# Rotary embedding on GpSimd: products of both halves at once

## The chip, the cores and the metric

The kernel runs as one program on 8 cores of one Trainium2 chip. The metric is the device time of the slowest core in microseconds; before the change the median of three runs is 2610.75 us (2610.69 to 2613.71).

## What is computed

One inference step of a 2-layer hybrid decoder, on 4 prompts of 4096 tokens and 128 samples of 4 tokens. Each layer normalises its input, projects it into two head groups (a sliding-window attention with 8 query heads, 2 key heads of 64 dims and a partial rotary embedding; and an HGRN2 gated linear recurrence), projects back and adds the residual, and then runs a squared-ReLU MLP of width 4096. The part that the change touches is the rotation of the first 16 dims of every query and key head:

```python
def partial_rotary(x, pos):
    half = ROT_DIM // 2                      # 8
    ...
    x1 = xf[..., :half]
    x2 = xf[..., half:ROT_DIM]
    out = concatenate([x1 * cos - x2 * sin, x2 * cos + x1 * sin, xf[..., ROT_DIM:]], axis=-1)
```

## The kernel before

Each core works through a list of tiles of 128 tokens (64 in a sample tile). Parts 0 and 1 are the first layer's prompt tiles (21 and 11), with one sample tile between them; part 2 has 21 stripped tiles (kind K) that only carry the recurrent state through layer 2, part 3 has 11 full tiles of layer 2, and a second sample tile ends the mixer work. 45 tiles rotate queries (43 prompt tiles and 2 sample tiles), and 46 rotate keys: the same 45 and the last stripped tile, whose keys the first tile of part 3 needs.

A planner in Python writes one order of steps before anything is built; every engine walks through that order and emits its own instructions with semaphore waits, so the order on each engine's queue is fixed. The mixer steps of a tile (`FORDER`: STATS, HT0, HT1, P1, P0, P3, QT, P2, ...) are interleaved with steps of the MLP of earlier tiles and of the attention of the tile before. The costs in the planner's tables (`PACE`, `RATE`) are constants and don't depend on what GpSimd runs.

The way of the queries in one tile:

- P0 on TensorE (line 1006) projects 512 query columns into a PSUM bank `FB`. ScalarE copies them scaled into `qa`, an f32 tile in SBUF (line 1278; `qa` and `cl` are slices of the tile `ft`). TensorE goes on with P3, the next projection, meanwhile.
- GpSimd (POOL) rotates `qa` in place and casts it to the bf16 tile `qab` (`rotary`, lines 1804 to 1819). It emits this at step P1 of the list, its own queue being in order. The four intermediate products lie in `cl`, a scratch slice that is free at this time.
- QT on TensorE (the helper's line 1011) waits for `qab` and transposes it into an `FB` bank; ScalarE and VectorE (lines 1363 and 1586) copy the result to `qT`. P2, the next projection, stands behind QT on TensorE's queue.

The way of the keys is the same with `ka` (2 heads, a slice of `kv`), `kab` and step KT, which comes some ten steps later in the tile. In part 2, the last stripped tile has KT directly behind its projection of keys and values.

On GpSimd the four products (lines 1810 to 1813) are followed by a wait for GpSimd's own instructions, the difference and the sum (1815, 1816), another such wait, and the cast (1819). For queries each product has 8 heads x 8 dims = 64 columns, for keys 2 x 8 = 16. Behind the rotation of the keys GpSimd's queue holds the copy of the values (1918), the gate arithmetic of the recurrence (1925 to 1952), the gathers of the next tile's input (2023) and the weight transfers with a cast (1895).

Of the kernel before, what the change touches and what calls it, by code (L numbers as in the profile page):

```python
# [9 lines left out]
ALU = mybir.AluOpType  # L10
# [93 lines left out]
def bc(ap, axis, shape):  # L104
    return ap.unsqueeze(axis).broadcast_to(shape)
# [625 lines left out]
def build_program():  # L731
# [71 lines left out]
    with ExitStack() as es:  # L803
# [42 lines left out]
        qa, e1, qh, fg, kk, cl = FT  # L846
# [71 lines left out]
        def before(t, n=1):  # L918

            return mixed[t['g'] - n] if t['g'] >= n else None  # L920

        def kv_before(t):

            if t['kind'] == 'K':
                return mixed[NA + NM]
            return tiles[t['k'] - 1] if t['k'] and tiles[t['k'] - 1]['kind'] == 'K' else before(t)
# [858 lines left out]
        def pool_program(en):  # L1785
            e = en.e

            def own(ins):
                ins.then_inc(pool_own.h, pool_own.up())
# [14 lines left out]
            def rotary(src, nh, cos_ap, sin_ap, dst, perm):  # L1804
                x1_ = src[:, :, 0:8]
                x2_ = src[:, :, 8:16]
                cb = bc(cos_ap, 1, [128, nh, 8])
                sn = bc(sin_ap, 1, [128, nh, 8])
                r0, r1, r2, r3 = [cl[:, q * 64:q * 64 + nh * 8].rearrange("p (h d) -> p h d", h=nh) for q in range(4)]
                own(e.tensor_tensor(out=r0, in0=x1_, in1=cb, op=ALU.mult))  # L1810
                own(e.tensor_tensor(out=r1, in0=x2_, in1=sn, op=ALU.mult))
                own(e.tensor_tensor(out=r2, in0=x2_, in1=cb, op=ALU.mult))
                own(e.tensor_tensor(out=r3, in0=x1_, in1=sn, op=ALU.mult))
                en.wait_own()
                own(e.tensor_tensor(out=x1_, in0=r0, in1=r1, op=ALU.subtract))
                own(e.tensor_tensor(out=x2_, in0=r2, in1=r3, op=ALU.add))
                en.wait_own()
                sv = src.rearrange("p (g j) d -> p g j d", g=2) if perm else src.rearrange("p h d -> p (h d)")
                return e.tensor_copy(out=dst, in_=sv)
# [9 lines left out]
            for s in steps:  # L1829
# [66 lines left out]
                elif kd_ == 'P1':  # L1896
                    p = before(t)
# [5 lines left out]
                    en.wait_ge(fb_done[t['p0'] % 2], t['p0'])  # L1903
                    ca_, sa_ = cos_sin(t)
                    rotary(qa.rearrange("p (h d) -> p h d", h=8), 8, ca_, sa_, qab[:].rearrange("p j g d -> p g j d"), True).then_inc(qab_rdy.h, qab_rdy.up(t['k']))
                elif kd_ in ('P2', 'KP1'):
                    p = kv_before(t)
# [5 lines left out]
                    if kd_ == 'KP1':  # L1913
                        en.wait_ge(bb_full, (2, tiles[t['k'] - 1]['kb']))
                    rotary(ka, 2, ca_, sa_, kab[:], False).then_inc(kab_rdy.h, kab_rdy.up(t['k']))
                    en.wait_ge(pv_part, kv_score(t))
                    en.wait_ge(pinit, 'z')
# [13 lines left out]
                elif kd_ == 'G5':  # L1931
# [3 lines left out]
                    p = before(t, 2)  # L1935
                    if p is not None:
                        en.wait_ge(bb_done[2], p['bo'])
                    e.tensor_tensor(out=gate[par][:].rearrange("p (h d) -> p h d", h=4), in0=qa.rearrange("p (h d) -> p h d", h=4),  # L1938
                                    in1=bc(onb[:], 1, [128, 4, 128]), op=ALU.mult).then_inc(gate_rdy.h, gate_rdy.up(t['k']))
                elif kd_ == 'CA':  # L1940
                    p = before(t)
# [5 lines left out]
                elif kd_ == 'BG':  # L1947
                    p = before(t, 2)
# [4 lines left out]
                elif kd_ == 'QE':  # L1953
                    p = before(t)
                    if p is not None:
                        en.wait_ge(bb_full, (2, p['bo']) if not p['smp'] else (0, p['sb'][0]))
                        if p['smp']:
                            en.wait_ge(fence2, p['k'])
                            p = before(p)
# [38 lines left out]
                elif kd_ == 'KM':  # L1998
                    e1p, kkp, fgp = k_tiles(t)
                    par = t['par']  # L2000
                    p = tiles[t['k'] - 2]
# [6 lines left out]
                elif kd_ == 'LX':  # L2008
                    xt = xtile(t)
                    if t['gather']:  # L2010
                        p = tiles[t['xfree']]
# [328 lines left out]
```

## Time and profile before

| | |
|---|---|
| median of three runs | 2610.75 us (2610.69 to 2613.71) |
| the profiled execution | 2619.84 us, its slowest core 2618.8 us |
| spans of the eight cores in it | 2596.0 to 2618.8 us |
| mean granted TensorE clock | 0.976 to 0.983 of full speed |

The profile is of core 3. It lists busy time per engine, a chain of work followed back from the last instruction, groups of instructions by source line, and who waited for whom. PE is TensorE, DVE is VectorE, ACT is ScalarE, POOL is GpSimd. The tile `qab` is written only by line 1819, so a wait of "PE FB L1011" for "POOL qab L1819" is the transpose of the queries waiting for the end of the rotation. Spans on POOL are rough; distances between starts of neighbouring instructions are the safer reading.

### The profile page before, as it was taken

Reading aid. Unit: us, or ns where it says so; the run is one execution under the profiler, and the core shown is the slowest. Engines: PE = TensorE matmul, PEld = TensorE weight load, DVE = VectorE, ACT = ScalarE, POOL = GpSimd, SP = SyncE. Lnnn points to the kernel's source line nnn. Section 1 sums busy time; section 2 is a strip of 40 time slices with the busy share of each in tenths; the row PEclk is TensorE's granted clock in tenths of the full one; section 3 lists DMA queues with packets and bytes.
Section 4 is the critical chain, followed back from the end, with each engine's and each line's share of the span. In section 5 each row is a group of like instructions: output and inputs, shape, how many; then the busy total and the mean of one; then the engine's idle time right before and its main releaser. Section 6 shows DMA issues by size and latency. Waiting matters only on the chain.

```text
span 2618.8 us, 53577 instructions; the slowest of 8 cores (2596.0 to 2618.8 us)
## 1 busy us (share of the span) xinstructions
PE 2416.6 (92%) x16251; PEld 1408.6 (54%) x16251; DVE 1543.9 (59%) x3346; ACT 1286.5 (49%) x3140; POOL 674.8 (26%) x1204
## 2 busy tenths in 40 slices
PE   3789999998999999996999999989899889999998
PEld 1356666565565555553655555545555445555454
DVE  1456766564666576564666665555456656677656
ACT  2465655554555433553555534454356766633312
POOL 3332222222223100432242303222233433310000
PEclk8899999999999999998999999999999999999999
DMA  9977479798777875698667772273223622255632
GB/s 166 136 131 188 144 192 205 168 201 165 153 152 165 197 228 194 136 217 164 141 155 176 182 247 86 88 236 111 66 69 117 194 73 81 77 138 170 194 98 100
DMA packets 167747, 399.50 MB, mean 153 GB/s; under 512 B 66736, under 2 KB 102752, under 8 KB 153056
## 3 DMA queue, kind: packets, MB, share of 16 engines
q1 hardware_dynamic: 144368, 306.38, 37.0%
q0 software_dynamic: 23104, 89.70, 24.4%
q8 instruction: 142, 2.33, 0.4%
q14 instruction: 133, 1.09, 0.2%
HBM read 395.15 MB, written 144.70 MB: 206 GB/s over the span
## 4 chain that ended last, share of the span: by engine, by line
PE 73%; DMA 12%; ACT 5%; issue 4%; DVE 4%; POOL 2%; SPq 0%; ACTq 0%; DVEq 0%; POOLq 0%
PE MB L1245 20%; PE MB L1253 19%; PE FB L1006 16%; DMA wu<-w_ub 6%; PE BB L1152 5%; DMA w_in_sb<-w_in 2%; PE FB L1027 1%; DMA pair<-xacc 1%; PE FB L1051 1%; PE MB L1036 1%; PE BB L1011 1%; PE FB L1063 1%; PE BB L1117 1%; PE FB L1057 1%; DVE xacc L1783 1%
## 5 line engine op out<-in xcount | busy, mean ns | idle before, releaser
L1245 PE MATMUL MB<-hTm,wu 128*128 128x384 bf16 (+4 forms) x4608 | 705.5, 298 | 46.5 <-DMA wu<-w_ub 32.1
L1253 PE MATMUL MB<-wd,uT 128*128 128x512 bf16 (+1 forms) x2880 | 724.8, 381 | 10.7 <-DVE xacc L1783 8.8
L1783 DVE SCALAR_TENSOR_TENSOR xacc<-MB,r2t,xacc 128x512 f32<-128x512 f32 (+1 forms) x720 | 533.2, 747 | 147.6 <-PE MB L1253 132.4
L1006 PE MATMUL FB<-w_in_sb,hT 128*128 128x512 bf16 (+1 forms) x2504 | 561.7, 370 | 37.6 <-DMA w_in_sb<-w_in 29.1
L1245 PEld LDWEIGHTS MB<-hTm,wu 128*128 128x128 bf16 x4608 | 421.0, 98 | 262.4 <-issue 64.2
L1511 ACT ACTIVATE uT<-MB 128x384 bf16<-128x384 f32 (+4 forms) x576 | 244.7, 427 | 529.2 <-PE MB L1245 526.0
L1775 DVE TENSOR_TENSOR uT<-uT 128x384 bf16<-128x384 bf16 (+4 forms) x576 | 220.1, 383 | 465.6 <-ACT uT L1511 462.4
L1253 PEld LDWEIGHTS MB<-wd,uT 128*128 128x128 bf16 (+1 forms) x2880 | 268.2, 99 | 269.3 <-issue 33.9
L1006 PEld LDWEIGHTS FB<-w_in_sb,hT 128*128 128x128 bf16 x2504 | 244.6, 99 | 278.7 <-issue 58.9
L1152 PE MATMUL BB<-w_o_sb,tq 128*128 128x512 bf16 x720 | 172.0, 387 | 3.5 <-ACT tq L1435 3.5
L1810 POOL TENSOR_TENSOR ft<-ft,cosp 128x64 f32<-128x64 f32 x43 | 13.6, 317 | 564.1 <-ACT ft L1278 537.8
L1152 PEld LDWEIGHTS BB<-w_o_sb,tq 128*128 128x128 bf16 x720 | 70.5, 99 | 85.7 <-issue 13.5
L1946 POOL TENSOR_TENSOR ke<-ft 128x512 bf16<-128x512 f32 x45 | 57.5, 1278 | 227.2 <-ACT ft L1383 220.7
L1432 ACT ACTIVATE pT<-BB 128x512 bf16<-128x512 f32 x170 | 100.4, 592 | 15.4 <-PE BB L1117 11.4
L1938 POOL TENSOR_TENSOR gate<-ft,onb 128x512 bf16<-128x512 f32 x45 | 57.9, 1288 | 191.9 <-DVE ft L1579 191.8
L1283 ACT ACTIVATE ft<-FB,sstat 128x512 f32<-128x512 f32 x90 | 61.8, 687 | 74.6 <-PE FB L1006 74.2
L1929 POOL TENSOR_TENSOR ft<-ft 128x512 f32<-128x512 f32 x44 | 55.8, 1269 | 148.2 <-DVE ft L1601 61.0
L1568 DVE TENSOR_TENSOR hT<-FB,gT 128x512 bf16<-128x512 f32 x132 | 89.8, 685 | 3.9 <-PE FB L1027 3.6
L1027 PE MATMUL FB<-identf,X 128*128 128x128 f32 x528 | 82.1, 282 | 8.4 <-DVE X L1749 3.3
L1925 POOL TENSOR_SCALAR ft<-ft 128x512 f32<-128x512 f32 x66 | 40.8, 618 | 174.4 <-ACT ft L1471 174.3
L1263 ACT ACTIVATE junk<-X 128x1024 bf16<-128x1024 f32 (+1 forms) x39 | 41.1, 1055 | 78.5 <-DVE X L1679 78.5
L1027 PEld LDWEIGHTS FB<-identf,X 128*128 128x128 f32 x528 | 66.1, 147 | 25.1 <-issue 10.3
(217 smaller groups left out, 3228.6 us busy)
## 6 DMA issues: line engine op xcount, KB each, us to landing
wu<-w_ub SPq DMA_DIRECT2D x136, 512.0 KB, 5.1
wd<-w_db SPq DMA_DIRECT2D x68, 1024.0 KB, 6.6
w_ub<-w_up POOLq DMA_DIRECT2D x40, 512.0 KB, 12.9
w_db<-w_dn POOLq DMA_DIRECT2D x20, 1024.0 KB, 21.5
xp<-X SPq DMA_DIRECT2D x39, 512.0 KB, 8.0
xacc<-xp SPq DMA_DIRECT2D x33, 512.0 KB, 6.4
pair<-xacc SPq DMA_DIRECT2D x32, 512.0 KB, 6.9
X<-pair SPq DMA_DIRECT2D x22, 512.0 KB, 4.9
```

Of the source, the lines that this page charges most:

```text
L1006: ins = e.matmul(FB[fb % 2][:, 0:c1 - c0], lhsT=hT[:, kc, :], rhs=w_in_sb[gi][:, kc, :], start=(kc == 0), stop=(kc == 7))
L1027: ins = e.transpose(FB[fb % 2][:, j * 128:j * 128 + 128], xtile(t)[:, kc * 128:(kc + 1) * 128], identf[:])
L1152: ins = e.matmul(BB[b_][:], lhsT=mixT[:, kc, :], rhs=w_o_sb[:, kc, half * 512:(half + 1) * 512], start=(kc == 0), stop=(kc == 7))
L1245: ins = e.matmul(MB[m % 3][:, 0:ntok], lhsT=wu[:, kc, f0:f0 + 128], rhs=hTm[:, kc, s['c0']:s['c0'] + ntok], start=(kc == 0), stop=(kc == 7))
L1253: ins = e.matmul(MB[m % 3][0:np_, :], lhsT=uT[s['ui']][:, fc, s['off']:s['off'] + np_], rhs=wd[:, fc, half * 512:(half + 1) * 512], start= ...
L1283: own(e.activation(out=e1, in_=FB[fb % 2][:], func=AF.Exp, scale=nrstd))
L1432: e.activation(out=pT[psi][:].rearrange("p h t -> p (h t)"), in_=BB[psi][:], func=AF.Exp, scale=0.125).then_inc(bb_done[psi].h, bb_done[ps ...
L1511: e.activation(out=uT[s['ui']][:, s['fc'], 0:ntok], in_=MB[m % 3][:, 0:ntok], func=AF.Relu).then_inc(mb_done[m % 3].h, mb_done[m % 3].up())
L1568: e.tensor_tensor(out=dst, in0=FB[fb % 2][:].rearrange("p (k t) -> p k t", k=4)[:, :, 0:np_], in1=bc(gT[:, gcol * 8 + half * 4:gcol * 8 + ...
L1775: e.tensor_tensor(out=u_, in0=u_, in1=u_, op=ALU.mult).then_inc(usq_done.h, usq_done.up(un))
L1783: e.scalar_tensor_tensor(out=xh, in0=MB[m % 3][0:np_, :], scalar=r2t[0:np_, t['g']:t['g'] + 1], in1=xh, op0=ALU.mult, op1=ALU.add).then_in ...
L1938: e.tensor_tensor(out=gate[par][:].rearrange("p (h d) -> p h d", h=4), in0=qa.rearrange("p (h d) -> p h d", h=4), in1=bc(onb[:], 1, [128, ...
```

## The change

The four products become two. One multiplies the 16 rotated dims of every head by the cosine row, used for both halves, and one multiplies them by the sine row; the difference and the sum pick their halves out of the two results. The waits, the difference, the sum and the cast stay, as do the scratch space of 256 columns and the place in the queue.

```diff
--- before.py
+++ after.py
@@ -1804,16 +1804,13 @@
             def rotary(src, nh, cos_ap, sin_ap, dst, perm):
                 x1_ = src[:, :, 0:8]
                 x2_ = src[:, :, 8:16]
-                cb = bc(cos_ap, 1, [128, nh, 8])
-                sn = bc(sin_ap, 1, [128, nh, 8])
-                r0, r1, r2, r3 = [cl[:, q * 64:q * 64 + nh * 8].rearrange("p (h d) -> p h d", h=nh) for q in range(4)]
-                own(e.tensor_tensor(out=r0, in0=x1_, in1=cb, op=ALU.mult))
-                own(e.tensor_tensor(out=r1, in0=x2_, in1=sn, op=ALU.mult))
-                own(e.tensor_tensor(out=r2, in0=x2_, in1=cb, op=ALU.mult))
-                own(e.tensor_tensor(out=r3, in0=x1_, in1=sn, op=ALU.mult))
+                xx = src[:, :, 0:16].rearrange("p h (s d) -> p h s d", s=2)
+                xc, xs_ = [cl[:, q * 128:q * 128 + nh * 16].rearrange("p (h s d) -> p h s d", h=nh, s=2) for q in range(2)]
+                own(e.tensor_tensor(out=xc, in0=xx, in1=bc(cos_ap.unsqueeze(1), 1, [128, nh, 2, 8]), op=ALU.mult))
+                own(e.tensor_tensor(out=xs_, in0=xx, in1=bc(sin_ap.unsqueeze(1), 1, [128, nh, 2, 8]), op=ALU.mult))
                 en.wait_own()
-                own(e.tensor_tensor(out=x1_, in0=r0, in1=r1, op=ALU.subtract))
-                own(e.tensor_tensor(out=x2_, in0=r2, in1=r3, op=ALU.add))
+                own(e.tensor_tensor(out=x1_, in0=xc[:, :, 0, :], in1=xs_[:, :, 1, :], op=ALU.subtract))
+                own(e.tensor_tensor(out=x2_, in0=xc[:, :, 1, :], in1=xs_[:, :, 0, :], op=ALU.add))
                 en.wait_own()
                 sv = src.rearrange("p (g j) d -> p g j d", g=2) if perm else src.rearrange("p h d -> p (h d)")
                 return e.tensor_copy(out=dst, in_=sv)
```

## Rows read from the trace of the kernel before

**Rows 1.** The page, busy time of each engine: us, share of the span, instructions

```profile
PE 2416.6 (92%) x16251; PEld 1408.6 (54%) x16251; DVE 1543.9 (59%) x3346; ACT 1286.5 (49%) x3140; POOL 674.8 (26%) x1204
```

**Rows 2.** the page, chain that ended last, shares of the span by engine

```profile
PE 73%; DMA 12%; ACT 5%; issue 4%; DVE 4%; POOL 2%; SPq 0%; ACTq 0%; DVEq 0%; POOLq 0%
```

**Rows 3.** POOL's instructions by line and shape: busy us, mean ns, idle before

```profile
L1929 POOL TENSOR_TENSOR ft<-ft 128x512 f32<-128x512 f32 x44 | 55.8, 1269 | 148.2 <-DVE ft L1601 61.0 <-DVE ft L1599 45.0 <-DVE ft L1604 42.2
...
L1819 POOL CAST qab<-ft 128x512 bf16<-128x512 f32 x45 | 29.0, 645 | 6.3 <-POOL ft L1816 0.4
...
L1810 POOL TENSOR_TENSOR ft<-ft,cosp 128x64 f32<-128x64 f32 x43 | 13.6, 317 | 564.1 <-ACT ft L1278 537.8 <-DMA sinp<-c_sinp 26.3
...
L1811 POOL TENSOR_TENSOR ft<-kv,sinp 128x16 f32<-128x16 f32 x44 | 11.3, 256 | 0.0
```

**Rows 4.** TensorE's waits, whole span: waiter, releaser, us in total, times, longest

```profile
PE MB L1245 <- DMA wu<-w_ub: 32.1, 5, 19.7
...
PE FB L1011 <- POOL qab L1819: 12.0, 12, 2.1
...
PE BB L1101 <- DVE tq L1647: 1.8, 1, 1.8
```

**Rows 5.** TensorE's waits from 0 to 1452 us

```profile
PE MB L1245 <- DMA wu<-w_ub: 31.8, 4, 19.7
...
PE FB L1011 <- POOL qab L1819: 3.7, 4, 1.5
```

**Rows 6.** TensorE's waits from 1452 to 2290 us

```profile
PE FB L1011 <- POOL qab L1819: 8.3, 8, 2.1
...
PE FB L1011 <- POOL kab L1819: 1.9, 1, 1.9
```

**Rows 7.** chain that ended last, in order of time (start us, us), in part 3

```profile
2072.55 0.32 POOL ft L1810
...
2074.78 0.96 POOL qab L1819
...
2075.99 0.38 PE FB L1011 x4
```

**Rows 8.** timeline of the stripped tile's key rotation

```profile
1862.77 0.22 POOL L1810 TENSOR_TENSOR ft<-kv,cosp 128x16 f32<-128x16 f32 x1 [3.26 <-ACT kv L1278]
...
1863.67 0.22 POOL L1815 TENSOR_TENSOR kv<-ft 128x16 f32<-128x16 f32 x1
...
1864.64 0.22 PE L1011 MATMUL FB<-identb,kab 128*128 128x128 bf16 x1 [1.90 <-POOL kab L1819]
```

**Rows 9.** timeline: start us, us, instruction; one query rotation, part 3

```profile
2203.63 0.32 POOL L1810 TENSOR_TENSOR ft<-ft,cosp 128x64 f32<-128x64 f32 x1 [12.20 <-ACT ft L1278]
2203.90 0.32 POOL L1811 TENSOR_TENSOR ft<-ft,sinp 128x64 f32<-128x64 f32 x1
...
2204.46 0.32 POOL L1813 TENSOR_TENSOR ft<-ft,sinp 128x64 f32<-128x64 f32 x1
...
2204.92 0.32 POOL L1815 TENSOR_TENSOR ft<-ft 128x64 f32<-128x64 f32 x1
...
2205.65 0.61 POOL L1819 CAST qab<-ft 128x512 bf16<-128x512 f32 x1
...
2206.51 0.38 PE L1011 MATMUL FB<-identb,qab 128*128 128x128 bf16 x4 [0.40 <-POOL qab L1819]
```

**Rows 10.** timeline around the longest of these waits

```profile
2104.44 0.32 POOL L1816 TENSOR_TENSOR ft<-ft 128x64 f32<-128x64 f32 x1
...
2104.77 0.68 DVE L1647 TENSOR_TENSOR tq<-tq,bg 128x512 bf16<-128x512 bf16 x1
2104.89 1.03 POOL L1819 CAST qab<-ft 128x512 bf16<-128x512 f32 x1
...
2106.17 0.38 PE L1011 MATMUL FB<-identb,qab 128*128 128x128 bf16 x4 [2.12 <-POOL qab L1819]
```

**Rows 11.** POOL by line and shape from 1930 to 2290 us

```profile
L1819 POOL CAST qab<-ft 128x512 bf16<-128x512 f32 x11 | 8.3, 756 | 1.5
```

## Prediction, made before the changed kernel was run

> **What bounds the kernel now.** I read the page's busy times first: TensorE is busy for 92% of the span and POOL, the only engine whose instructions change, for 26% [rows 1]. The chain that ended last gives POOL 2% and TensorE 73% [rows 2]. So POOL's busy time is no price by itself; what counts is where somebody waits for the end of a rotation. Next I read POOL's instructions by line. The first product of a query rotation has 564.1 us of idle time before it, nearly all until ScalarE has written the queries [rows 3]: POOL is ready early, and each rotation begins when its input arrives. A shorter rotation then ends earlier by its full saving, and nothing queued ahead of it can eat that. Last I read TensorE's waits. In 12 of the 45 tiles it stood idle for `qab`, 12.0 us in all, at most 2.1 us [rows 4]; 4 of them lie before 1452 us (3.7 us), 8 behind it (8.3 us), and behind it there is one for `kab`, of 1.9 us [rows 5, 6]. These 13 places are the ones where the change can reach the end. The chain in order of time confirms it for one of them: it runs from the first product through the cast into the transpose of the queries [rows 7].
>
> **What is removed and added.** Queries: four products of 64 columns, 0.317 us each, go; two of 128 columns come. Keys: four of 16 columns go; two of 32 come. The trace has no two-input POOL instruction of 128 or 32 columns, but it has the shape on either side. 512 columns take 1.269 us, 64 take 0.317 [rows 3]: (1.269 - 0.317) / 448 = 2.1 ns per column more. From 16 columns (0.22 us undisturbed [rows 8]) to 64 it is 0.097 / 48 = 2.0 ns. So I estimate 0.317 + 64 x 0.0021 = 0.45 us for 128 columns and 0.22 + 16 x 0.0020 = 0.25 us for 32. The form of the operands changes too: an access with heads, halves and dims instead of heads and dims, the cosine repeated over two axes instead of one. Before, 64 columns in runs of 8 with a repeated cosine lie on the same line as 512 columns in one run, to 0.1 ns per column, so short runs and a repeated operand cost nothing that the rows show; a third axis is shown by no row of products. I bound it from both sides. Below: the wider product costs no more than the narrow one, 0.317. Above: it costs as much as two narrow ones, 0.634. I take 0.45, since the nearest rows on both sides give one straight line.
>
> Now the path. In an undisturbed tile the four products start 0.28 us apart (2203.63, 2203.90, ..., 2204.46), 0.04 us less than one lasts, and the difference starts 0.46 us after the last product's start: 1.29 us from the first product to the difference [rows 9]. After the change: 0.45 - 0.04 = 0.41 us to the second product, then 0.46 + (0.45 - 0.317) = 0.60 us to the difference, 1.01 us in all. A query rotation ends 0.28 us earlier. For keys: 0.90 us before [rows 8], which is three distances of 0.22 - 0.04 = 0.18 us and a last step of 0.36; after, 0.21 + 0.36 + 0.03 = 0.60 us, so 0.30 us earlier. By the two bounds a query rotation gains 0.55 us (0.277 + 0.46 = 0.74 us in all) or loses 0.08 us (0.594 + 0.777 = 1.37 us), a key rotation gains 0.36 or loses 0.08.
>
> Off the path: POOL loses 4 x 45 x 0.317 = 57 us of query products and gets 2 x 45 x 0.45 = 41 us; keys go from 4 x 46 x 0.256 = 47 us (their mean of [rows 3], which holds disturbed ones) to about 24 us. That is some 40 of its 674.8 busy us, worth nothing in itself. The difference, the sum and the cast keep their shapes; the halves that they read now lie 16 columns apart instead of 8 (the head's own halves were read 64 apart at the same price), so I cost this at nothing. No wait is added, and nothing is moved past POOL's or SP's queue. The instructions behind a rotation (the copy of the values, the gate arithmetic, a gather, a weight transfer) can start up to 0.3 us sooner. The gate arithmetic waits for VectorE anyway (148.2 us of idle time before line 1929 [rows 3]), so I count nothing for that. The planner's order is unchanged.
>
> **The sum.** In the 32 or 33 tiles in which TensorE doesn't wait, other work hides the rotation and the saving is nothing. In the 12 in which it does, 12 x 0.28 = 3.4 us; the one wait for keys, 0.3 us. Together 3.7 us. Is every wait longer than the saving? The shortest that I looked at is 0.40 us [rows 9], so at 0.28 none is used up; at the bound of 0.55 us five waits, all of 0.4 us like that one, would be, and the total is 5 x 0.40 + 7 x 0.55 + 0.36 = 6.2 us. At the other bound it is 13 x 0.08 = 1.0 us slower. What is late next, where the wait shrinks: still the rotation, by what is left of the wait. Behind the transpose TensorE runs P2, on whose result ScalarE and VectorE then wait, so the shift is handed on. The profiled execution took 2619.84 us, of which 1 us lies around the longest span; it would become 2616.1 us. It is 9.1 us above the median of the runs shown; nothing ties the saving to that excess, so I take the same 3.7 us off the median: 2607.0 us.
>
> **A term left open: collisions with VectorE.** Around the longest wait the cast begins at 2104.89 us, while VectorE's product at line 1647 (both inputs in SBUF) runs from 2104.77 to 2105.45, and the cast takes 1.03 us there [rows 10] instead of the 0.61 of an undisturbed tile [rows 9]. From 1930 to 2290 us the casts of the queries have a mean of 0.756 us over 11 [rows 11]: 11 x (0.756 - 0.61) = 1.6 us too much, four such delays of 0.4 us. If the cast is ready 0.28 us sooner, at 2104.61, it comes ahead of that instruction of VectorE. Then it is not held up, and the rotation ends 0.7 us earlier in those four tiles. VectorE's product would pay 0.4 us; TensorE waits for it once in the whole span, 1.8 us [rows 4]. The Trainium skill states the rule in "SBUF — State Buffer", section "Who interferes with whom": VectorE and GpSimd share a pair of ports, a VectorE instruction with two SBUF inputs contends with a GpSimd instruction that reads SBUF, and whichever issues first holds it to its end. The trace agrees at this place: the cast's 0.42 us too much is near the 0.56 us that line 1647 still had to run.
>
> **Rivals.**
> - *A, the forecast*: 13 places give 3.7 us, the collisions fall as they did or even out: 2607.0 us. For it: the straight line of the durations and POOL's idle time ahead of every rotation. Chance 0.45.
> - *B, the collisions go*: the cast gets ahead of line 1647 in the four tiles of part 3, 4 x 0.4 = 1.6 us more, 5.3 us in all: 2605.4 us. For it: in those tiles the cast comes only 0.12 us behind VectorE's start, less than the saving. Against it: the wait for line 1647 (1.8 us) may be on TensorE's way in one tile, and with other offsets a collision may arise in a tile that has none. Chance 0.25.
> - *C, absorbed*: the early 4 of the 12 waits (4 x 0.28 = 1.1 us) lie before TensorE's waits for weights, 31.8 us in 4 [rows 5], whose end DMA traffic sets; what is won before them is waited away there, and in part 3 another chain catches up in half of the cases. Then 1 to 2 us are left: 2609.2 us. Chance 0.18.
> - *D, slower*: the third axis makes the product dearer. The place is lines 1810 and 1811 of the rotation, in the 13 places and in those tiles where the margin is small. A query rotation breaks even when a product of 128 columns takes d with 2d + 0.10 = 1.29, so 0.59 us; it loses 0.4 us in each of 13 places, 5.2 us in all, at 0.79 us: 2616 us. Against it: the line of the durations. For it: no row shows such an access. Chance 0.12, which includes a schedule that falls unluckily on eight cores whose spans differ by more than this change is worth.
>
> **Range and chances.** 0.2% of 2610.75 us is 5.2 us, about what a measurement of this kernel can tell from no change. The gain at the lower bound of the product and without collisions is 6.2 + 1.6 = 7.8 us: 2603 us. On the other side stand case D's 0.79 us products and the 3 us by which single runs differ; I go to 2615. B is at 5.3 us just beyond the threshold and so splits about evenly between faster and same; with the cheap-product part of A, faster has 0.30. Slower has 0.10 out of D, and same the remaining 0.60.
>
> **What would show it.** Products of 128 columns at 0.45 us, of 32 at 0.25; 1.01 us from the first product to the difference. Wait for `qab` down from 12.0 us by 3.4 (A) or 5 (B), at about 12 places; the mean cast in part 3 at 0.756 us (A) or 0.61 (B). If `qab` waits fall by 3 us or more and the time doesn't, C is right. A product above 0.59 us means D. What would make all of it wrong: a change of more than 8 us either way, which no wait in these rows can pay for and which would have to come from the DMA waits.

## The result, and the profile after

The changed kernel takes 2604.23 us (median of 13 runs) against 2610.69 us for the kernel before in the same comparison (13 runs). The ratio is 0.9971 with a 95% interval of 0.9964 to 0.9979, that is 7.6 us less (5.5 to 9.4 us); the medians alone differ by 6.5 us. The kernel is faster, and by a little more than the 0.2% that the prediction took as the limit of what can be told. In this and the comparisons below a median can hold runs that were disturbed on the chip; the ratios and intervals leave them out.

The page of the changed kernel, busy times and the chain that ended last (before: [rows 1, 2]):

```profile
PE 2401.9 (92%) x15969; PEld 1412.3 (54%) x16251; DVE 1549.0 (60%) x3346; ACT 1286.6 (49%) x3140; POOL 646.6 (25%) x1022
...
PE 78%; DMA 7%; issue 4%; ACT 4%; DVE 4%; POOL 2%; ACTq 0%; DVEq 0%; SPq 0%; POOLq 0%
```

POOL has 182 instructions fewer (two in each of 45 + 46 rotations) and 28 busy us less, where the prediction had some 40; the account of the prediction below says why. The next view is POOL's instructions by line and shape, with busy us, mean ns and the idle time before them (before: [rows 3]):

```profile
L1816 POOL CAST qab<-ft 128x512 bf16<-128x512 f32 x45 | 27.5, 611 | 6.0
...
L1809 POOL TENSOR_TENSOR ft<-ft,cosp 128x128 f32<-128x128 f32 x43 | 19.5, 452 | 578.3 <-ACT ft L1278 549.3 <-DMA sinp<-c_sinp 29.0
...
L1812 POOL TENSOR_TENSOR ft<-ft 128x64 f32<-128x64 f32 x45 | 14.6, 324 | 6.5
...
L1810 POOL TENSOR_TENSOR ft<-kv,sinp 128x32 f32<-128x32 f32 x44 | 12.8, 292 | 0.0
```

A product of 128 columns takes 0.452 us and the estimate was 0.45. A product of 32 takes 0.292 in the mean, disturbed ones included (the same mean was 0.256 for 16 columns), and its undisturbed value is 0.252 to 0.257. So the third axis of the operand costs nothing that can be seen: 128 columns lie on the line of 64 and 512. The cast of the queries has come down from 0.645 to 0.611 us, although nothing in it was changed.

TensorE's waits on the slowest core of the changed kernel, first from 0 to 1452 us, then from 1452 to 2290 us (before: [rows 5, 6]):

```profile
PE MB L1245 <- DMA wu<-w_ub: 20.5, 3, 10.7
...
PE FB L1011 <- POOL qab L1816: 4.8, 3, 2.5
```

```profile
PE FB L1011 <- POOL qab L1816: 4.5, 6, 1.4
...
PE BB L1101 <- DVE tq L1647: 2.2, 1, 2.2
...
PE FB L1011 <- POOL kab L1816: 1.6, 1, 1.6
```

Behind 1452 us the waits for `qab` fell from 8.3 us in 8 to 4.5 us in 6, and the one for `kab` from 1.9 to 1.6 us. All eight cores have the same there: 8.3 us each before, 4.5 or 4.6 us after. The early part is less regular: this core shows 4.8 us, core 3 shows 2.9 and the other six 2.3 or 2.4. The 2.5 us that this core has more are one wait, in a tile in which core 3 had no wait for `qab` before.

The view of waits lists no idle time of 0.15 us or less, and so it makes some waits vanish that only got short. This is a tile of part 3 in the changed kernel whose wait was 0.40 us before [rows 9]:

```profile
2191.24 0.56 PE L1086 MATMUL BB<-tq,KC 128*128 128x32 bf16 x16
2191.91 0.38 PE L1011 MATMUL FB<-identb,qab 128*128 128x128 bf16 x4
```

The instruction before the transposes ends at 2191.24 + 0.56 = 2191.80, and TensorE still stands idle for 0.11 us.

Now the timeline of the changed kernel in the tile that had the longest wait (before: [rows 10]):

```profile
2089.71 0.45 POOL L1809 TENSOR_TENSOR ft<-ft,cosp 128x128 f32<-128x128 f32 x1 [10.76 <-ACT ft L1278]
...
2090.12 0.45 POOL L1810 TENSOR_TENSOR ft<-ft,sinp 128x128 f32<-128x128 f32 x1
...
2090.72 0.32 POOL L1812 TENSOR_TENSOR ft<-ft 128x64 f32<-128x64 f32 x1
...
2091.45 0.61 POOL L1816 CAST qab<-ft 128x512 bf16<-128x512 f32 x1
2091.62 0.98 DVE L1647 TENSOR_TENSOR tq<-tq,bg 128x512 bf16<-128x512 bf16 x1
...
2092.31 0.38 PE L1011 MATMUL FB<-identb,qab 128*128 128x128 bf16 x4 [1.41 <-POOL qab L1816]
```

From the first product to the difference it is 2090.72 - 2089.71 = 1.01 us, as worked out. The cast now starts 0.17 us ahead of VectorE's line 1647 instead of 0.12 us behind it. It takes 0.61 us instead of 1.03, and this time line 1647 takes 0.98 us instead of 0.68. TensorE's wait is 1.41 us instead of 2.12: 0.7 us, of which 0.28 are the rotation and 0.42 the collision. In the other three tiles with a collision the order has turned round in the same way.

### The profile page after: what moved, and what is told of

Read it like the earlier page. It is cut to its first block, busy times and chain, and to the rows that moved or that the text cites. A ratio compares the mean times of both kernels' runs of the same rounds, so it can differ in the third digit from the quotient of the medians.

```text
span 2600.5 us, 53113 instructions; the slowest of 8 cores (2579.1 to 2600.5 us)
## 1 busy us (share of the span) xinstructions
PE 2401.9 (92%) x15969; PEld 1412.3 (54%) x16251; DVE 1549.0 (60%) x3346; ACT 1286.6 (49%) x3140; POOL 646.6 (25%) x1022
## 4 chain that ended last, share of the span: by engine, by line
PE 78%; DMA 7%; issue 4%; ACT 4%; DVE 4%; POOL 2%; ACTq 0%; DVEq 0%; SPq 0%; POOLq 0%
PE MB L1245 21%; PE MB L1253 20%; PE FB L1006 17%; PE BB L1152 6%; DMA wu<-w_ub 3%; DMA w_in_sb<-w_in 2%; PE FB L1051 2%; PE FB L1027 1%; PE MB L1036 1%; PE BB L1011 1%; PE FB L1063 1%; PE BB L1117 1%; PE FB L1057 1%; DMA xp<-X 1%; DVE xacc L1783 1%
## 5 line engine op out<-in xcount | busy, mean ns | idle before, releaser
L1253 PE MATMUL MB<-wd,uT 128*128 128x512 bf16 (+1 forms) x2715 | 693.2, 380 | 19.6 <-DVE xacc L1783 8.2
L1006 PE MATMUL FB<-w_in_sb,hT 128*128 128x512 bf16 (+1 forms) x2410 | 552.1, 371 | 43.2 <-DMA w_in_sb<-w_in 27.1
L1809 POOL TENSOR_TENSOR ft<-ft,cosp 128x128 f32<-128x128 f32 x43 | 19.5, 452 | 578.3 <-ACT ft L1278 549.3
L1679 DVE TENSOR_TENSOR X<-X,BB 128x512 f32<-128x512 f32 x78 | 53.4, 685 | 44.2 <-PE BB L1152 44.0
```

Source lines behind the costliest of these rows:

```text
L1006: ins = e.matmul(FB[fb % 2][:, 0:c1 - c0], lhsT=hT[:, kc, :], rhs=w_in_sb[gi][:, kc, :], start=(kc == 0), stop=(kc == 7))
L1253: ins = e.matmul(MB[m % 3][0:np_, :], lhsT=uT[s['ui']][:, fc, s['off']:s['off'] + np_], rhs=wd[:, fc, half * 512:(half + 1) * 512], start= ...
```

## The experiments

Two theories were set against each other. P (path): the change pays where TensorE waits for the rotated queries, by the shorter rotation and by the collisions that it dissolves. D (DMA): fewer GpSimd instructions help the weight transfers that GpSimd issues, in the first half. D was formed from the two profiles: with the median of the eight cores, ScalarE's 1650th activation (the count is good to one or two; one more or less moves the times by at most 0.5 us) comes 14.6 us sooner in the changed kernel, at 1299.8 instead of 1314.5 us, and only the rest of the difference arises behind it. Since the early part turned out to vary by itself, I also worked out from the start times in each trace how long a core takes from ScalarE's 1650th to its 3000th activation, and give the median of the eight cores as "the late stretch". It holds the end of part 1, part 2, part 3 and the second sample tile. The four tiles with a collision lie in it, and so do 9 of the 13 waits. It is 1091.5 us before the change and 1085.5 after.

### 1. The kernel before once more

No edit.

> The kernel before, unchanged, as one more entry of the comparison. Both theories: ratio to the kernel before within 0.9985 to 1.0015, as nothing differs. Its profile shows how far a profiled execution of the same program can lie from the first one (2619.84 us), and at which point of the program such a difference arises. If the time at which ScalarE reaches its 1650th instruction (1314.5 us as median of the cores in the first profile, 1299.8 after the change) varies by 10 us between two executions of the same program, the early part of the difference between the two profiles is no effect of the change.

Measured: 2611.74 us, ratio 1.0002 (0.9990 to 1.0014). In its profile ScalarE's 1650th activation comes at 1301.0 us, 13.5 us sooner than in the first profile of the same program. TensorE's waits from 0 to 1452 us on the slowest core of this execution, and then two from 1452 to 2290 us:

```profile
PE MB L1245 <- DMA wu<-w_ub: 19.5, 3, 10.2
PE FB L1011 <- POOL qab L1819: 6.9, 5, 3.2
```

```profile
PE FB L1011 <- POOL qab L1819: 8.3, 8, 2.1
...
PE BB L1101 <- DVE tq L1647: 2.2, 1, 2.2
```

The wait for weights is 19.5 us on this core and 18.4 on core 3, which had 31.8 in the first profile [rows 5], without any change of the program. The early wait for `qab` varies too, 6.9 us here and 3.7 there. Behind 1452 us it is the same 8.3 us in 8. So the first profile of the kernel before was slow in its early part, and 13.5 of the 14.6 us between the two profiles arise without the change. Its late stretch is 1091.0 us. The wait for line 1647 (L1101) is 2.2 us here too, and so its 2.2 us after the change, against 1.8 in the first profile [rows 4], cannot be charged to the change.

### 2. Queries alone

```diff
+                if nh == 8:
+                    xx = src[:, :, 0:16].rearrange("p h (s d) -> p h s d", s=2)
...
+                else:
+                    own(e.tensor_tensor(out=r0, in0=x1_, in1=cb, op=ALU.mult))
...
```

> Two products for the queries, four for the keys as before. Theory P (path: the change pays where TensorE waits for the rotated queries, by 0.28 us at 12 places, and by 0.4 us more where the cast no longer runs into VectorE): all but the keys' 0.3 us, ratio about 0.997 to 0.998, casts of the queries at 0.61 us. Theory D (DMA: fewer GpSimd instructions let its weight transfers out earlier, in the first 1300 us): half of the removed instructions are gone, so half of the gain, ratio about 0.9985.

Measured: 2604.45 us, ratio 0.9968 (0.9954 to 0.9982); late stretch 1086.1 us. TensorE's waits from 1452 to 2290 us:

```profile
PE FB L1011 <- POOL qab L1829: 4.6, 6, 1.4
...
PE FB L1011 <- POOL kab L1829: 1.9, 1, 1.9
```

The queries alone give the whole effect within the interval, and the collisions are gone (mean cast 0.609 us). That speaks for P; D had expected half, 0.9985, which is just outside the interval.

### 3. Keys alone

```diff
+                if nh == 2:
+                    xx = src[:, :, 0:16].rearrange("p h (s d) -> p h s d", s=2)
...
+                else:
+                    own(e.tensor_tensor(out=r0, in0=x1_, in1=cb, op=ALU.mult))
...
```

> Two products for the keys, four for the queries as before. Theory P: one place of 0.3 us, ratio 0.9995 to 1.000, casts of the queries held up in part 3 as before. Theory D: half of the removed instructions, half of the gain, ratio about 0.9985.

Measured: 2609.93 us, ratio 0.9986 (0.9969 to 1.0003). The interval holds both expectations, so the time decides nothing. The waits do, over the whole span:

```profile
PE FB L1011 <- POOL qab L1829: 12.3, 12, 2.1
...
PE FB L1011 <- POOL kab L1829: 1.6, 1, 1.6
```

The wait for `kab` has its new length, 1.6 us, and that for `qab` the old one; the casts of the queries have their old mean of 0.645 us, and the late stretch is 1091.4 us. The keys are worth the 0.3 us of their one wait there, which no timing here can resolve.

### 4. The change with its latency given back

```diff
                 own(e.tensor_tensor(out=xs_, in0=xx, ...))
+                if nh == 8:
+                    own(e.tensor_tensor(out=cl[:, 256:320]..., in0=x1_, in1=bc(cos_ap, 1, [128, 8, 8]), op=ALU.mult))
                 en.wait_own()
```

> The changed kernel with one more product of 64 columns (0.28 us, its result unused) behind the two in each query rotation, so that the cast of the queries starts where it did before the change, with 137 GpSimd instructions fewer than before. Theory P: the gain of the queries goes: ratio 0.9985 to 1.000, waits for qab back at about 12 us, and four casts in part 3 at about 1.03 us again. Theory D: three quarters of the gain stay, ratio about 0.998.

Measured: 2611.77 us, ratio 1.0002 (0.9992 to 1.0012), late stretch 1091.0 us. One tile of part 3 in its timeline, and TensorE's wait from 1452 to 2290 us:

```profile
2095.45 0.45 POOL L1809 TENSOR_TENSOR ft<-ft,cosp 128x128 f32<-128x128 f32 x1 [9.48 <-ACT ft L1278]
...
2096.27 0.32 POOL L1812 TENSOR_TENSOR ft<-ft,cosp 128x64 f32<-128x64 f32 x1
...
2097.35 0.68 DVE L1647 TENSOR_TENSOR tq<-tq,bg 128x512 bf16<-128x512 bf16 x1
2097.46 1.04 POOL L1818 CAST qab<-ft 128x512 bf16<-128x512 f32 x1
...
2098.76 0.38 PE L1011 MATMUL FB<-identb,qab 128*128 128x128 bf16 x4 [2.12 <-POOL qab L1818]
```

```profile
PE FB L1011 <- POOL qab L1818: 8.3, 8, 2.1
```

GpSimd has 137 instructions fewer than before the change, and the gain is gone to the last 0.1%. From the first product to the cast it is 2.01 us here, 2104.89 - 2102.86 = 2.03 before. The cast is behind line 1647 again (by 0.11 us) and takes 1.04 us again. The waits are 8.3 us in 8 again. This is the experiment that decides between the two: D had three quarters of the gain left.

### 5. A little of the latency given back

```diff
                 own(e.tensor_tensor(out=xs_, in0=xx, ...))
+                if nh == 8:
+                    own(e.memset(cl[:, 256:257], 0.0))
                 en.wait_own()
```

> The changed kernel with a memset of one column (some 0.1 us) between the two products of the queries and their wait: about half of the saved latency is given back, so the cast comes about 0.15 to 0.2 us earlier than before the change instead of 0.28. It then still starts ahead of VectorE's instruction at line 1647 (which began 0.12 us before the cast in the kernel before). If the collisions are a term of their own, they stay away: casts of part 3 at 0.61 us, waits for qab behind 1452 us near 4.5 + 8 x 0.1 = 5.3 us, ratio about 0.9975. If the gain goes by latency alone, in proportion, the waits are near (8.3 + 4.5) / 2 = 6.4 us and the ratio is 0.9985.

Measured: 2607.05 us, ratio 0.9976 (0.9950 to 1.0003). Both expected ratios lie in the interval. The timeline of one tile of part 3, and the wait:

```profile
2086.69 0.46 POOL L1809 TENSOR_TENSOR ft<-ft,cosp 128x128 f32<-128x128 f32 x1 [10.62 <-ACT ft L1278]
...
2087.50 0.10 POOL L1812 MEMSET ft<- 128x1 f32 x1
...
2088.47 0.61 POOL L1818 CAST qab<-ft 128x512 bf16<-128x512 f32 x1
2088.60 1.03 DVE L1647 TENSOR_TENSOR tq<-tq,bg 128x512 bf16<-128x512 bf16 x1
...
2089.34 0.38 PE L1011 MATMUL FB<-identb,qab 128*128 128x128 bf16 x4 [1.46 <-POOL qab L1818]
```

```profile
PE FB L1011 <- POOL qab L1818: 4.7, 6, 1.5
```

The memset shifted the cast by no more than 0.04 us: 1.78 us from the first product to the cast, 1.74 in the changed kernel. So the edit didn't give back half of the latency, and the 4.7 us of waits decide nothing between the two expectations: the 5.3 and the 6.4 us were worked out for a larger shift. The late stretch is 1085.3 us, as in the changed kernel. What it shows is again the order of the two: the cast starts 0.13 us ahead of line 1647, takes 0.61 us, and line 1647 takes 1.03.

### 6. More latency: two and four products more per query rotation

```diff
                 own(e.tensor_tensor(out=r3, in0=x1_, in1=sn, op=ALU.mult))
+                if nh == 8:
+                    for q in range(2):          # range(4) in the second kernel
+                        own(e.tensor_tensor(out=cl[:, 256 + 64 * (q % 4):320 + 64 * (q % 4)]..., in0=x1_, in1=cb, op=ALU.mult))
```

> The kernel before with two more products of 64 columns in each query rotation, 0.55 us longer. Theory P: 12 x 0.55 = 6.6 us slower plus tiles that join, 6 to 14 us, ratio 1.002 to 1.005; less if the later cast slips behind VectorE's instruction at line 1647 and is no longer held up by it (up to 1.6 us). Theory D: half of four more products, 3.5 us.

> The kernel before with four more products of 64 columns in each query rotation (results unused), 1.1 us longer in 45 tiles. Theory P: at least 12 x 1.1 = 13 us slower, and more, as tiles whose transpose had less than 1.1 us of margin join: 13 to 30 us, ratio 1.005 to 1.011. Theory D: 180 more GpSimd instructions, as many as the change removes, so about the gain mirrored, 7 us, ratio 1.003.

Measured: with two, 2628.65 us, ratio 1.0050 (1.0032 to 1.0068); with four, 2693.97 us and ratio 1.0177 (1.0151 to 1.0203), which is 46 us on 2610.6. The late stretch is 1098.8 and 1112.1 us. TensorE's waits over the whole span, two more and then four more:

```profile
PE FB L1011 <- POOL qab L1822: 26.8, 27, 3.0
```

```profile
PE FB L1011 <- POOL qab L1822: 58.5, 41, 4.1
```

| | latency added | waits for qab | ratio x 2610.6 us |
|---|---|---|---|
| the change | -0.28 us | 9.4 us in 9 | -7.6 us |
| before | 0 | 12.0 us in 12 | 0 |
| two more | +0.55 us | 26.8 us in 27 | +13 us |
| four more | +1.1 us | 58.5 us in 41 | +46 us |

The waits of the slowest core and the time rise together, and faster than the latency: from 12 places to 27 and 41 of 45. (The early part moves the first two rows by some 3 us from one execution to the next: the repeat of the kernel before has 15.2 us in 13 on its slowest core.) Two more came out within P's 6 to 14 us. Four more came out far above its 13 to 30, because I had underrated how many tiles join; D's 7 us is further off still. The collisions change too, which the waits alone don't tell. With two more products the cast begins when line 1647 has ended in three of the four tiles and is held up in one (mean cast 0.616 us on this core), as the expectation had allowed for. With four more it is held up in 16 tiles (mean 0.744 us). So this table is no measure of latency alone.

### 7. A shorter rotation yet

```diff
+                if perm:
+                    gj = lambda v: v.rearrange("p (g j) d -> p g j d", g=2)
+                    own(e.tensor_copy(out=dst[:, :, :, 16:64], in_=gj(src[:, :, 16:64])))
+                    en.wait_own()
+                    own(e.tensor_tensor(out=dst[:, :, :, 0:8], in0=gj(xc[:, :, 0, :]), in1=gj(xs_[:, :, 1, :]), op=ALU.subtract))
+                    return e.tensor_tensor(out=dst[:, :, :, 8:16], in0=gj(xc[:, :, 1, :]), in1=gj(xs_[:, :, 0, :]), op=ALU.add)
                 en.wait_own()
```

> The changed kernel, with the difference and the sum of the queries written straight into the bf16 tile and the cast cut to the 48 other dims of each head and put between the products and their wait. Behind the cast there is no second wait, and the way from the first product to the end of the tile is about 0.41 + 0.41 + 0.5 + 0.1 + 0.28 + 0.32 = 2.0 us instead of 2.4. Theory P: 0.35 us at each of the 9 waits that are left, about 3 us faster than the changed kernel, ratio 0.995 to 0.997. Theory D: as the changed kernel, 0.997.

Measured: 2603.49 us, ratio 0.9963 (0.9945 to 0.9981). TensorE's waits from 1452 to 2290 us:

```profile
PE BB L1101 <- DVE tq L1647: 2.8, 1, 2.8
PE FB L1011 <- POOL qab L1816: 2.7, 4, 1.1
```

The waits for `qab` fell again, by 1.8 us, as theory P wants. The times can't say whether the kernel gained by it: the interval, 4.7 us to either side, holds P's 0.995 to 0.997 as well as the 0.9961 of the changed kernel, measured again in experiment 8. The late stretch is 1087.3 us, no shorter than the 1085.5 to 1087.3 of the three profiles of the changed kernel. Of the 1.8 us, 0.6 are found again in another wait (L1101, 2.8 us instead of 2.2); where the rest went stays open. This version isn't shown to beat the changed kernel.

### 8. The changed kernel again, twice

> The changed kernel again. Theory P: ratio 0.996 to 0.998. Its profile is a second execution of the changed program: TensorE's waits for qab 7 to 9 us and mean cast 0.61 us again, because the queues' order sets them, while the waits for weights (21.9 us on the slowest core in the first profile of the changed kernel, 32.1 before) may come out anywhere between.

> The changed kernel once more, beside the next three. Theory P: 2603 to 2606 us, ratio 0.9965 to 0.998, TensorE's waits for qab behind 1452 us 4.5 us in 6.

The first comparison gave no ratio; the two lowest of its seven runs are 2601.4 and 2603.1 us. In the second it is 2603.55 us, ratio 0.9961 (0.9942 to 0.9980). Waits for `qab` behind 1452 us are 4.5 and 4.6 us in 6 and the mean cast is 0.61 us in both. The late stretch is 1087.3 and 1086.3 us. So over three executions of the changed kernel it is 4 to 6 us below the 1091.0 to 1091.5 of the kernel before.

### 9. The transposes behind the next projection

```diff
-FORDER = ('STATS', 'HT0', 'HT1', 'P1', 'P0', 'P3', 'QT', 'P2', 'Q2', ...
+FORDER = ('STATS', 'HT0', 'HT1', 'P1', 'P0', 'P3', 'P2', 'QT', 'Q2', ...
```

> The changed kernel with the transposes of the queries behind the next projection (P2) in the order of steps: the rotation has some 2 us more to end, so TensorE's waits for qab should all but go (under 2 us in the whole span). Theory P: up to 6.8 us more than the change, ratio 0.994 to 0.997, less by what ScalarE and VectorE lose as their steps of P2 come before the copy of the queries; a new wait, for the bank that P2 needs or for qT, may take it all back.

> The same order of steps on the kernel before, with its four products. Theory P: where nobody waits for the rotation, the change is worth nothing: this kernel and e11_late_qt differ by less than 0.1%, and the waits for qab are small in both. Theory D: the removed instructions keep their worth whoever waits, and this one is 0.2 to 0.3% slower than e11_late_qt.

Measured: on the changed kernel 2616.09 us, ratio 1.0026 (1.0002 to 1.0050), some 12 us slower than the changed kernel in its own order (2603.55). The waits for `qab` are gone, and TensorE waits for others instead, over the whole span:

```profile
PE FB L1006 <- DVE ft L1575: 20.3, 18, 2.3
...
PE BB L1128 <- ACT pT L1432: 11.1, 7, 4.2
```

VectorE's line 1575 reads the bank of P2, and the projection behind QT needs that bank: a new wait of 20.3 us, and that for `pT` was 4.1 before. On the kernel before, the comparison gave no ratio; the lowest run is 2618.09 us, against 2612.96 on the changed kernel. These 5.1 us are what D expected, and P had less than 2.6 us, but they rest on one run each. In the profiles the late stretch is 1092.4 us on the changed kernel and 1094.5 on the one before. Of these 2.1 us, 1.1 are waits for a rotation that are left in the kernel before (0.8 us for `qab`, and 1.9 instead of 1.6 for `kab`), and its four collisions are still there (mean cast 0.645 us). So the edit didn't take away every wait, and whether the change is worth nothing where nobody waits stays undecided.

## Why the prediction came out as it did

- *What bounds the kernel, and where the change can reach the end*: right. The waits for the rotation are the places that the profile shows; with the latency given back (experiment 4) the whole gain goes, and with the queries alone (2) it stays.
- *The price of the wider products*: right. 0.45 us for 128 columns was 0.452, 1.01 us from first product to difference was 1.01, and 0.25 us for 32 columns was 0.252 to 0.257 undisturbed. The prediction's saving in POOL's busy time was too high (40 us, measured 28). It added up whole durations, but neighbouring products overlap by 0.04 us, and busy time counts an overlap once: 45 x 0.28 + 46 x 0.30 = 26 us, by the prediction's own figures for the path, and 1.5 us of shorter casts. Nothing hung on it.
- *The sum of case A*: this is the step that missed. "The collisions fall as they did or even out" was taken as likeliest, and they went, all four. Behind 1452 us the waits for `qab` fell by 3.8 us, and A had 8 x 0.28 = 2.2. Place by place it isn't quite 8 x 0.28 + 4 x 0.4: in the four tiles with a collision they fell by 0.70 to 0.81 us, 2.9 in all, and in the other four by 0.28, 0.40, 0.16 and not at all, 0.8 in all. Why two of these fell short stays open. That line 1647 would pay was right as well (0.68 to 0.98 us), and nobody waited longer for it than in a repeat of the kernel before.
- *Case B* is what happened, and its 5.3 us lie just under the interval of 5.5 to 9.4. The waits account for most of it: behind 1452 us 3.8 + 0.3 us, and before it 3.7 - 2.3 = 1.4 us where it can be read (cores 0 and 5 of the changed kernel), 5.5 us in all. That is still too much, since the view of waits lists no idle time of 0.15 us or less. Of the five waits of 0.40 us three fell by 0.28 us as forecast and so drop out of the view whole (the timeline of one of them is shown with the profile after). With such remainders counted, the fall is 3.6 + 0.3 us behind 1452 us and 1.1 us before it, 5.0 us in all. The 1.5 to 2.6 us between this and the measured 6.5 to 7.6 are not settled. The late stretch shortened by 4 to 6 us, which leaves about 2 us for the early one, where two profiles of one program already lie 13 us apart.
- *Case C* has nothing for it: it had 1 to 2 us left, and 5.5 at least were measured. *Case D* fell with the durations of the products.
- *Range and chances*: 2604.2 us is inside 2602.5 to 2615, by luck in part: the range reached down so far for a product of 0.317 us, and the product took 0.452. And "within 0.2%" had 0.60, "faster" 0.30, and the ratio lies beyond 0.2% by little. The rows held what was needed to weigh B above A. The cast was 0.12 us behind line 1647 and the saving was 0.28 us, in a queue whose order and distances the changed durations fix; that is arithmetic, no matter of chance.

## What to carry to other kernels

Before pricing a shorter instruction on a side engine, find who waits for it: here an engine that was busy for 26% of the span lost 28 busy us, and what can be accounted for of the time won, 5.0 of 6.5 to 7.6 us, came from 13 waits. At each of those places compare start times with those of the other engines too: a cast that begins 0.12 us behind a conflicting instruction is freed by a shift of 0.28 us and yields 0.4 us beyond it. A wait that vanishes from a list may only have fallen below what the list shows. Compare profiles of two versions only where a repeat of the same version agrees with itself: the waits for the rotation in the second half repeated to 0.1 us, the waits for weights differed by 13.

## What the runs showed of the hardware

- GpSimd's f32 product of two operands takes 0.22, 0.25, 0.32, 0.45 and 1.27 us for 16, 32, 64, 128 and 512 columns per partition, one line of 0.19 us + 2.1 ns per column. Runs of 8, a third axis or an operand repeated over two axes don't move it off this line by more than 0.01 us. Of the 0.32 us of 64 columns 0.19 don't depend on the width, so two of 128 columns replace four of 64 with a gain.
- GpSimd's cast and VectorE's product with both inputs in SBUF (line 1647) hold each other up, whichever comes second: the cast takes 1.03 instead of 0.61 us when it starts 0.12 us later, and line 1647 takes 0.98 instead of 0.68 us when the cast starts 0.17 us ahead. The Trainium skill says so in "SBUF — State Buffer", section "Who interferes with whom"; the trace agrees in both directions, though the one behind loses 0.14 us less than the other still had to run (0.42 of 0.56 us, 0.30 of 0.44).
- A memset of one column, 0.10 us long in the profile, put between the products and GpSimd's wait, delayed the cast by 0.04 us only (1.78 instead of 1.74 us from the first product to the cast).
